# Layer 1's experts: low parts of the values' odd tiles made by GpSimd, ScalarE's high parts made ahead of the gelu

## The chip, the cores and the metric

The kernel runs on one core of one Trainium2 chip. The metric is the device time of one execution in microseconds (us). TensorE (PE, its weight loads PEld), VectorE (DVE), ScalarE (ACT), GpSimd (POOL) and the queues that start DMAs (SP above all) run programs of their own and meet at semaphores.

## The reference, cut to what matters

A two-layer diffusion backbone over 256 latent and 256 context tokens of width 1024. Each layer has a token mixer and then a product-key expert mixer, `peer_ffn`: every token picks 8 x 16 experts out of 16384 and sums gated values of them.

```python
def chunk(h):
    q = (h @ wq).reshape(t, PEER_HEADS, 2, PEER_DQ // 2)
    s = jnp.einsum('thpd,hpnd->thpn', q, sub_keys).astype(F32)
    ...
    gate = jax.nn.softmax(best_s, axis=-1)
    act = jax.nn.gelu(jnp.einsum('td,thkd->thk', h, u[idx]).astype(F32))
    return jnp.einsum('thk,thkd->td', (gate * act).astype(v.dtype), v[idx])
```

Only layer 1's experts are touched, and of the last layer only the 256 latent tokens count.

## The kernel before, in words

**Dense experts.** Of layer 1's 256 tokens, 192 are computed densely: all 16384 experts go by in 128 tiles j of 128 experts, and the gates (zero for experts not chosen) weigh the gelus. The other 64 tokens are computed by gathering: GpSimd starts 128 gathers (`G.indirect_dma_start`, line 2719), 64 of u for the scores and then 64 of v for the sums, one for each step, each of one chosen expert's row on each of the 128 partitions, into a ring of four slots (`RING_G`, `row_in`, `row_use`).

**One tile.** A tile has two slots, q = j % 2. SP loads u (line 698) and v (line 705), 512 KB each. fp32 products are made of three products of split parts: ScalarE copies u to `u_hi` in fp32r (line 1632), VectorE makes `u_lo = u - u_hi` (line 2349); the same for v with `v_hi` (line 1711) and `v_lo` (line 2376), and for the weights p with `p_hi` (lines 1714, 1715) and `p_lo` (line 2378). TensorE's `scores` (lines 1172, 1174, 16 matmuls) give the scores in PSUM, VectorE's reduce (line 2359) adds their two halves, ScalarE makes the gelu (line 1704), VectorE multiplies gates and gelus (line 2374, the product), and TensorE's `outputs` (lines 1235, 1247, 10 matmuls) add p times v to PSUM.

**Orders written out by hand.** TensorE: scores j+1, outputs j, scores j+2, and so on. VectorE in step j: reduce j, u_lo j+1, product j, v_lo j, p_lo j, then the work on one gather (score, line 2408, or weighted sum, line 2414), and every eight steps small copies (lines 2504, 2511). ScalarE in step j: u_hi j+1, gelu j, v_hi j, p_hi j. GpSimd, while the tiles go by: gathers alone, each waiting for its ring slot. SP: u of the tile after next, then v, then gates.

**Two stretches.** The first 24 tiles (`KA`) have their scores and gelus made earlier and stored (with GpSimd's subtractions at line 2685), so in their steps (here stretch A) VectorE has only product, v_lo, p_lo and row, and TensorE only the outputs. The other 104 tiles make stretch B. Waits for v: `v_h[q]` counts v_hi, `v_l[q]` v_lo; TensorE's outputs and SP's next load of the slot wait for `v_l`, ScalarE's v_hi for the load and for `y_ac[q]`, the outputs two tiles back.

Of the kernel before, what the change touches and what calls it, by code (L numbers as in the profile page):

```python
# [18 lines left out]
ALU = mybir.AluOpType  # L19
ACT = mybir.ActivationFunctionType  # L20
# [22 lines left out]
RING_G = 4  # L43
# [11 lines left out]
NK = 128  # L55
# [4 lines left out]
KA = [24, 24]  # L60
# [7 lines left out]
HALF = P // 2  # L68
# [29 lines left out]
def build(nc, a):  # L98
    ctx = ExitStack()
    with ctx:  # L100
# [20 lines left out]
        v_hi, v_lo = v_parts[:, 0:2, :], v_parts[:, 2:4, :]  # L121
# [150 lines left out]
        v_h = [sem(f"v_high{i}") for i in range(2)]  # L272
# [73 lines left out]
        u_raw = ar(0, 2048, s=2, d=D)  # L346
# [1059 lines left out]
        def _(act):  # L1406
# [134 lines left out]
            def peer(p):  # L1541
# [87 lines left out]
                def high_u(q, N):  # L1629
                    act.wait_ge(u_in[q], 16 * N + 16)  # L1630
                    act.wait_ge(s_pe[q], N)
                    af_(u_hi[:, q, :], u_raw[:, q, :], ACT.Copy).then_inc(u_h[q], 1)  # L1632
# [58 lines left out]
                for at in range(4):  # L1691
# [4 lines left out]
                        weigh(0, last + 1)  # L1696
                    store(1, last, at, ND[p] // 64 - 1)

                def step(q, N, nq, nN, more=True, own=True, raw=v_raw, done=v_in, n_in=None):
                    if more:  # L1700
                        high_u(nq, nN)
                    if own and p:
                        act.wait_ge(s_sum[q], N + (SUMMED - N0 - K0 // 2 + 1))
                        af_(act_s[:, q, 0:ND[p]], act_s[:, q, 0:ND[p]], ACT.Gelu_apprx_tanh).then_inc(s_act[q], 1)
                    elif own:
                        act.wait_ge(s_pe[q], N + 1)
                        act.wait_ge(p_do[q], 1 + N)
                        af_(act_s[:, q, 0:ND[p]], banks[q][:, 0:ND[p]], ACT.Gelu_apprx_tanh).then_inc(s_act[q], 1)  # L1708
                    act.wait_ge(done[q], 16 * (N if n_in is None else n_in) + 16)
                    act.wait_ge(y_ac[q], 1 + N)  # L1710
                    af_(v_hi[:, q, :], raw[:, q, :], ACT.Copy).then_inc(v_h[q], 1)  # L1711
                    act.wait_ge(p_do[q], 1 + N + 1)
                    if p:
                        af_(p_two[:, q, 0:HALF], prod[:, q, 0:HALF], ACT.Copy)
                    af_(p_hi(p)[:, q, 0:ND[p]], prod[:, q, 0:ND[p]], ACT.Copy).then_inc(p_h[q], 1)
# [89 lines left out]
        def _(dve):  # L1805
# [362 lines left out]
            def peer(p, finish_rows):  # L2168
# [184 lines left out]
                def step(r, q, N, G, nq, nN, more=True, own=True, raw=v_raw):  # L2353


                    if own and p:
                        dve.wait_ge(s_pe[q], N + 1)
                        dve.wait_ge(p_do[q], 1 + N)
                        V.tensor_reduce(act_s[:, q, 0:ND[p]], banks[q][:, 0:2 * ND[p]].rearrange("p (x t) -> p t x", x=2), AX.X, ALU.add).then_inc(s_sum[q], 1)  # L2359
                    if more:  # L2360
                        low_u(nq, nN)
                    if own:
                        dve.wait_ge(s_act[q], 1 + N + 1)
                    else:
                        dve.wait_ge(act_in[r % 4], 16 * (p * (KA[0] // 4) + r // 4) + 16)
                    dve.wait_ge(p_l[q], 1 + N)
                    slot = (r // 4) % 2
                    if r % 4 == 0:
                        dve.wait_ge(gin_in[slot], G)
                    gates = gin[:, slot] if own or r >= 8 else gin_first[slot]  # L2370
                    if r % 4 == 0 and not own and r < 8:
                        dve.wait_ge(g_first, 2 * p + slot + 1)
                    weights, gelus = (x[:, 0:ND[p]].rearrange("p (c t) -> p c t", t=GCH) for x in (prod[:, q], act_s[:, q] if own else act_ring[r % 4]))
                    V.tensor_tensor(weights, gelus, gates[:, 0:ND[p] // GCH, (r % 4) // 2, :, r % 2], ALU.mult).then_inc(p_do[q], 1)  # L2374
                    dve.wait_ge(v_h[q], N + 1)
                    V.tensor_tensor(v_lo[:, q, :], raw[:, q, :], v_hi[:, q, :], ALU.subtract).then_inc(v_l[q], 1)  # L2376
                    dve.wait_ge(p_h[q], N + 1)
                    V.tensor_tensor(p_lo(p)[:, q, 0:ND[p]], prod[:, q, 0:ND[p]], p_hi(p)[:, q, 0:ND[p]], ALU.subtract).then_inc(p_l[q], 1)  # L2378

# [246 lines left out]
        def _(pool):  # L2626
# [18 lines left out]
            def peer(p):  # L2645
# [65 lines left out]
                else:  # L2711
                    pool.wait_ge(idx_ok, 2)
                    pool.wait_ge(g_out[0], 1 + 16 * (SPILLED[p][0] + SPILLS[p][0]))
                    pool.wait_ge(g_first, 4)
                    for x in range(2 * HALF):
                        c = x % RING_G
                        if x >= RING_G:
                            pool.wait_ge(row_use[c], USED + x // RING_G)
                        G.indirect_dma_start(rows[:, c, :], None,
                                             a["ug"].rearrange("l e d -> (l e) d") if x < HALF else a["v"].rearrange("l j i d -> (l j i) d"),  # L2720
                                             bass.IndirectOffsetOnAxis(ap=rowno[:, x // HALF, x % HALF:x % HALF + 1], axis=0)
                                             ).then_inc(row_in[c], 16)
                norms(LN_BASE[p], range(len(BLOCKS[p])))

            peer(0)
# [79 lines left out]
```

## Time and profile before

| | before |
|---|---|
| median of 3 runs | 2734.68 us (2733.04 to 2737.76) |
| span of the profiled execution | 2737.4 us |
| TensorE busy | 2605.7 us (95%) |
| VectorE busy | 2238.5 us (82%) |
| ScalarE busy | 1158.3 us (42%) |
| GpSimd busy | 867.7 us (32%) |
| layer 1's experts, stretch A | about 2150 to 2218 us of the span |
| layer 1's experts, stretch B | about 2231 to 2718 us of the span |

Only the span of the profiled execution is known, not a device time of its own; it lies within the spread of the three runs. A row of a timeline gives the start in us from the span's start, the length in us, engine, line, operation, what it writes and reads, and in brackets how long the engine was idle before it and what released it. Busy shares don't show waiting within an instruction: an instruction that is blocked after its start counts as busy.

### The profile page before, as it was taken

The page shows a single profiled execution, that of the slowest core. Times are in us where ns is not written, and L with a number is a line of the kernel's source. Part 1 is how long each engine was busy: PE and PEld are TensorE (multiplying, and loading weights), DVE is VectorE, ACT ScalarE, POOL GpSimd, SP SyncE. Part 2 cuts the span into 40 slices and gives each one's busy share as a digit, 9 for nine tenths or more (in the row PEclk, how much of TensorE's full clock was granted, in tenths as well). Part 3 has the DMA queues.
Part 4 walks back from the last instruction along what each step waited for, and adds up shares of the span by engine and source line. Part 5 has one row for each costly group of instructions (what it writes and reads, how often), then busy time and mean ns, then how long its engine had stood idle before and what let it go on. Part 6 is the DMA issues. An engine that isn't in the chain of part 4 may idle for free. (4 is left out here: it accounts for less than half of the span.)

```text
span 2737.4 us, 41447 instructions
## 1 busy us (share of the span) xinstructions
PE 2605.7 (95%) x14062; PEld 2257.5 (82%) x14062; DVE 2238.5 (82%) x4267; ACT 1158.3 (42%) x1916; POOL 867.7 (32%) x666
## 2 busy tenths in 40 slices
PE   7999999999989999999999999899999789999997
PEld 4788875899978899999999999775698668888886
DVE  5888886798878788888888888855488779999999
ACT  5333332333753333333333333315355546656664
POOL 0000001554852344443333333200487522111221
PEclk9999999999999999999999999999999999999999
DMA  6323232234799999998888889630356999999996
GB/s 273 123 77 130 78 137 103 92 128 163 214 328 372 331 336 333 337 340 316 310 307 309 312 307 313 226 116 1 139 160 186 347 349 356 365 337 366 358 359 233
DMA packets 247820, 682.14 MB, mean 249 GB/s; under 512 B 20172, under 2 KB 106804, under 8 KB 244020
## 3 DMA queue, kind: packets, MB, share of 16 engines
q1 hardware_dynamic: 192436, 479.73, 48.6%
q0 software_dynamic: 55296, 201.35, 20.6%
q8 instruction: 41, 0.67, 0.1%
q14 instruction: 47, 0.39, 0.0%
HBM read 635.08 MB, written 45.92 MB: 249 GB/s over the span
## 5 line engine op out<-in xcount | busy, mean ns | idle before, releaser
L1247 PE MATMUL bank<-v_parts,p_parts 128*128 128x512 f32 x3072 | 744.8, 393 | 8.4 <-DVE p_parts L2378 8.4
L1247 PEld LDWEIGHTS bank<-v_parts,p_parts 128*128 128x128 f32 x3072 | 578.8, 189 | 127.7 <-issue 8.1
L1182 PE MATMUL bank<-h_parts,u_hi 128*128 128x384 f32 (+1 forms) x2048 | 505.6, 330 | 1.8 <-DVE u_lo L2349 1.8
L1182 PEld LDWEIGHTS bank<-h_parts,u_hi 128*128 128x128 f32 x2048 | 367.0, 188 | 10.7 <-DVE u_lo L2349 2.7
L2376 DVE TENSOR_TENSOR v_parts<-arena,v_parts 128x1024 fp32r<-128x1024 f32 x256 | 313.5, 1225 | 49.6 <-ACT v_parts L1711 47.1
L1182 PE MATMUL bank<-h_parts,u_lo 128*128 128x384 f32 (+1 forms) x1024 | 337.7, 330 | 0.0
L1711 ACT ACTIVATE v_parts<-arena 128x1024 fp32r<-128x1024 f32 x256 | 269.2, 1051 | 76.6 <-PE bank L1247 63.2
L2708 POOL DMA_INDIRECT arena<-in_v,arena x128 | 196.7, 1537 | 321.2 <-DVE arena L2398 297.4
L1708 ACT ACTIVATE arena<-bank 128x384 f32<-128x384 f32 x104 | 51.1, 491 | 554.6 <-PE bank L1182 549.1
L2349 DVE TENSOR_TENSOR u_lo<-arena,u_hi 128x1024 fp32r<-128x1024 f32 x208 | 253.5, 1219 | 18.0 <-ACT u_hi L1632 16.4
L2708 POOL DMA_INDIRECT arena<-in_ug,arena x128 | 177.8, 1389 | 265.8 <-DVE arena L2391 239.7
L1172 PE MATMUL bank<-h_parts,u_hi 128*128 128x384 f32 x832 | 247.2, 362 | 13.6 <-DVE u_lo L2349 13.5
L1632 ACT ACTIVATE u_hi<-arena 128x1024 fp32r<-128x1024 f32 x208 | 219.4, 1055 | 76.9 <-DMA arena<-in_u 76.3
L2374 DVE TENSOR_TENSOR arena<-arena 128x384 f32<-128x384 f32 (+1 forms) x256 | 117.1, 458 | 119.8 <-ACT arena L1708 104.5
L1174 PE MATMUL bank<-h_parts,u_lo 128*128 128x192 f32 x832 | 210.0, 252 | 0.0
L1182 PEld LDWEIGHTS bank<-h_parts,u_lo 128*128 128x128 f32 x1024 | 192.7, 188 | 0.0
L1172 PEld LDWEIGHTS bank<-h_parts,u_hi 128*128 128x128 f32 x832 | 158.1, 190 | 24.2 <-issue 10.9
L2398 DVE SCALAR_TENSOR_TENSOR arena<-arena 128x1024 f32<-128x1024 f32 x128 | 164.1, 1282 | 6.8
L1235 PE MATMUL bank<-v_parts,p_parts 128*128 128x512 f32 x512 | 146.5, 408 | 21.5 <-DVE p_parts L2378 21.5
L907 PE MATMUL bank<-h_parts,u_hi 128*128 128x512 f32 x512 | 164.5, 402 | 2.2 <-DVE u_lo L1844 2.2
L1174 PEld LDWEIGHTS bank<-h_parts,u_lo 128*128 128x128 f32 x832 | 160.7, 193 | 3.2
L1226 PE MATMUL bank<-arena 128*128 128x128 f32 x1152 | 144.4, 286 | 14.2 <-DVE arena L2331 13.9
(345 smaller groups left out, 4613.8 us busy)
## 6 DMA issues: line engine op xcount, KB each, us to landing
arena<-in_u SPq DMA_DIRECT2D x256, 512.0 KB
arena<-in_v SPq DMA_DIRECT2D x256, 512.0 KB
arena<-in_wm SPq DMA_DIRECT2D x80, 512.0 KB
arena<-in_wst SPq DMA_DIRECT2D x19, 2048.0 KB, 8.3
gate_scratch<-arena SPq DMA_DIRECT2D x18, 2048.0 KB, 8.7
arena<-gate_scratch SPq DMA_DIRECT2D x30, 768.0 KB
arena<-in_whd SPq DMA_DIRECT2D x8, 2560.0 KB, 9.1
arena<-gate_scratch SPq DMA_DIRECT2D x30, 384.0 KB
```

The source lines that it names most:

```text
L907: last = mm(out, w[:, k, :], x, start=(k == 0 and i == 0), stop=(k == KT - 1 and i == 2))
L1172: mm(banks[q][:, 0:2 * n_t].rearrange("p (x t) -> p x t", x=2), high[:, q, col], h_parts[:, :, k, DS[p]], start=(k == 0), stop=(k == KT - ...
L1174: last = mm(banks[q][:, n_t:2 * n_t], low[:, q, col], h_hi[:, k, DS[p]], start=False, stop=(k == KT - 1), skip_group_check=True)
L1182: last = mm(banks[q][:, 0:ND[p]], w[:, q, col], h[:, k, DS[p]], start=(n3 == 0), stop=(n3 == 3 * KT - 1))
L1235: mm(banks[4 + half][:, :], p_two[:, q, :], y[:, q, 512 * half:512 * half + 512], start=(first and i == 0), stop=(final and i == 1))
L1247: last = mm(banks[2 + 2 * b + half][:, :], x[:, q, at:at + P], y[:, q, col], start=(first and i == 0), stop=(final and i == 2))
L1632: af_(u_hi[:, q, :], u_raw[:, q, :], ACT.Copy).then_inc(u_h[q], 1)
L1711: af_(v_hi[:, q, :], raw[:, q, :], ACT.Copy).then_inc(v_h[q], 1)
L2349: V.tensor_tensor(u_lo[:, q, :], u_raw[:, q, :], u_hi[:, q, :], ALU.subtract).then_inc(u_l[q], 1)
L2376: V.tensor_tensor(v_lo[:, q, :], raw[:, q, :], v_hi[:, q, :], ALU.subtract).then_inc(v_l[q], 1)
L2398: V.scalar_tensor_tensor(y_tok, rows[:, x % RING_G, :], p16[:, x:x + 1], y_tok, ALU.mult, ALU.add).then_inc(row_use[x % RING_G], 1)
L2708: G.indirect_dma_start(rows[:, c, :], None, a["ug"].rearrange("l e d -> (l e) d") if x < PH * TOPK else a["v"].rearrange("l j i d -> (l j ...
```

## The change

For odd tiles of layer 1 the subtraction v_lo leaves VectorE's step and is done by GpSimd, in its loop over the gathers. For all tiles of layer 1 ScalarE's v_hi moves from behind the gelu to ahead of it. GpSimd's first four gathers come ahead of the loop as before; in iteration j it subtracts (odd j) and then starts the gathers whose slots come free by that step. Layer 0 is unchanged.

```diff
+                def high_v(q, N, raw, done, n_in):
+                    act.wait_ge(done[q], 16 * (N if n_in is None else n_in) + 16)
+                    act.wait_ge(y_ac[q], 1 + N)
+                    af_(v_hi[:, q, :], raw[:, q, :], ACT.Copy).then_inc(v_h[q], 1)
+
                 def step(q, N, nq, nN, more=True, own=True, raw=v_raw, done=v_in, n_in=None):
                     if more:
                         high_u(nq, nN)
+                    if p:
+                        high_v(q, N, raw, done, n_in)
                     if own and p:
                         act.wait_ge(s_sum[q], N + (SUMMED - N0 - K0 // 2 + 1))
                         af_(act_s[:, q, 0:ND[p]], act_s[:, q, 0:ND[p]], ACT.Gelu_apprx_tanh).then_inc(s_act[q], 1)
...
-                    act.wait_ge(done[q], 16 * (N if n_in is None else n_in) + 16)
-                    act.wait_ge(y_ac[q], 1 + N)
-                    af_(v_hi[:, q, :], raw[:, q, :], ACT.Copy).then_inc(v_h[q], 1)
+                    if not p:
+                        high_v(q, N, raw, done, n_in)
...
-                    dve.wait_ge(v_h[q], N + 1)
-                    V.tensor_tensor(v_lo[:, q, :], raw[:, q, :], v_hi[:, q, :], ALU.subtract).then_inc(v_l[q], 1)
+                    if not (p and q):
+                        dve.wait_ge(v_h[q], N + 1)
+                        V.tensor_tensor(v_lo[:, q, :], raw[:, q, :], v_hi[:, q, :], ALU.subtract).then_inc(v_l[q], 1)
...
-                    for x in range(2 * HALF):
+
+                    def gather(x):
                         c = x % RING_G
                         if x >= RING_G:
                             pool.wait_ge(row_use[c], USED + x // RING_G)
...
+                    for x in range(RING_G):
+                        gather(x)
+                    x = RING_G
+                    for j in range(NK):
+                        if j % 2:
+                            raw = u_raw if j < KA[p] and j % 4 >= 2 else v_raw
+                            pool.wait_ge(v_h[1], PAIRS * p + j // 2 + 1)
+                            G.tensor_tensor(v_lo[:, 1, :], raw[:, 1, :], v_hi[:, 1, :], ALU.subtract).then_inc(v_l[1], 1)
+                        while x < min(2 * HALF, j + RING_G + 1 if j < KA[p] else j + RING_G):
+                            gather(x)
+                            x += 1
```

## Rows read from the trace of the kernel before

**Rows 1.** Windows of 10 us: PE, PEld, DVE, ACT, POOL busy (count), PEclk, DMA share, GB/s.

```profile
2180.00:2190.00 10.00, 9.22 (x38) 6.46 (x36) 10.00 (x19) 5.31 (x12) 6.90 (x4) 1.00 1.03 402
...
2360.00:2370.00 10.00, 10.00 (x61) 9.20 (x60) 10.00 (x16) 6.49 (x12) 1.88 (x2) 1.00 0.99 366
```

**Rows 2.** Timeline of one step in stretch B, all engines: start us, us, engine, line.

```profile
2400.76 0.35 DVE L2374 TENSOR_TENSOR arena<-arena 128x192 f32<-128x192 f32 x1
...
2401.10 1.23 DVE L2376 TENSOR_TENSOR v_parts<-arena,v_parts 128x1024 fp32r<-128x1024 f32 x1
...
2401.26 0.33 PE L1172 MATMUL bank<-h_parts,u_hi 128*128 128x384 f32 x1
...
2401.31 0.35 ACT L1715 ACTIVATE p_parts<-arena 128x192 fp32r<-128x192 f32 x1
...
2402.24 0.35 DVE L2378 TENSOR_TENSOR p_parts<-arena,p_parts 128x192 fp32r<-128x192 f32 x1
...
2402.51 1.22 DVE L2408 CUSTOM_DVE_ANT_0 arena<-arena 128x1024 f32<-128x1024 f32 x1
...
2403.71 0.56 DVE L2359 TENSOR_REDUCE arena<-bank 128x192 f32<-128x384 f32 x1
...
2404.01 0.94 POOL L2719 DMA_INDIRECT arena<-in_ug,arena  x1 [3.55 <-DVE arena L2408]
...
2404.18 1.22 DVE L2349 TENSOR_TENSOR u_lo<-arena,u_hi 128x1024 fp32r<-128x1024 f32 x1
...
2405.81 0.33 PE L1172 MATMUL bank<-h_parts,u_hi 128*128 128x384 f32 x1
```

**Rows 3.** VectorE's timeline (two reduces), then the chain of waits (u_lo eight steps apart).

```profile
2353.19 0.55 DVE L2359 TENSOR_REDUCE arena<-bank 128x192 f32<-128x384 f32 x1
...
2357.68 0.55 DVE L2359 TENSOR_REDUCE arena<-bank 128x192 f32<-128x384 f32 x1
...
2349.16 1.22 DVE u_lo L2349
...
2386.15 1.22 DVE u_lo L2349
```

**Rows 4.** GpSimd and VectorE at once: timelines at 469 and 2057 us, groups by shape.

```profile
469.06 2.36 POOL L2674 TENSOR_TENSOR v_parts<-arena,v_parts 128x1024 fp32r<-128x1024 f32 x1 [17.18 <-DVE u_lo L2148]
...
468.90 1.28 DVE L2040 TENSOR_TENSOR arena<-bank,arena 128x512 f32<-128x512 f32 x2
470.29 2.21 DVE L2065 SCALAR_TENSOR_TENSOR arena<-arena 128x1024 f32<-128x1024 f32 x1
...
475.75 1.23 DVE L2065 SCALAR_TENSOR_TENSOR arena<-arena 128x1024 f32<-128x1024 f32 x1
...
2057.08 6.09 POOL L2685 TENSOR_TENSOR v_parts<-arena,v_parts 128x1024 fp32r<-128x1024 f32 x2 [0.29 <-ACT v_parts L1598]
...
L2265 DVE TENSOR_TENSOR arena<-arena 128x1024 bf16<-128x1024 bf16 x1 | 2.8, 2764 | 0.0
...
L2265 DVE TENSOR_TENSOR arena<-arena 128x1024 bf16<-128x1024 bf16 x1 | 0.7, 692 | 0.0
```

**Rows 5.** Line 2685, GpSimd's subtraction of the value parts: ns min/median/max.

```profile
L2685 POOL TENSOR_TENSOR v_parts<-arena,v_parts x24: 2373/2402/3290, 572.8 to 2070.6; 128x1024 fp32r<-128x1024 f32 x24
```

**Rows 6.** Stretch A, timelines of VectorE, GpSimd and ScalarE.

```profile
2150.21 0.35 DVE L2374 TENSOR_TENSOR arena<-arena 128x192 f32<-128x192 f32 x1
...
2150.57 1.95 POOL L2719 DMA_INDIRECT arena<-in_ug,arena  x1 [5.73 <-DVE arena L2408]
...
2153.03 0.35 DVE L2374 TENSOR_TENSOR arena<-arena 128x192 f32<-128x192 f32 x1
...
2223.61 1.06 ACT L1632 ACTIVATE u_hi<-arena 128x1024 fp32r<-128x1024 f32 x1 [7.53 <-DMA arena<-in_u]
```

**Rows 7.** ScalarE's timeline in stretch B, a step in which v comes late.

```profile
2262.80 1.06 ACT L1632 ACTIVATE u_hi<-arena 128x1024 fp32r<-128x1024 f32 x1 [1.17 <-DMA arena<-in_u]
...
2265.45 1.06 ACT L1711 ACTIVATE v_parts<-arena 128x1024 fp32r<-128x1024 f32 x1 [0.81 <-DMA arena<-in_v]
```

## Prediction, made before the changed kernel was built or run

> **What bounds the kernel now.** I read the share of each engine by stretch first, then one step of the loop on all engines in order of time, then the chain of waits, and last every place where GpSimd and VectorE ran at once. "Step" is one expert tile j of layer 1 as VectorE walks it: reduce (L2359), u_lo (L2349), product (L2374), v_lo (L2376), p_lo (L2378), row work (L2408 or L2414).
>
> Layer 1's experts fall into two stretches. Stretch A, 2150 to 2218 us, runs 24 tiles whose scores were made earlier. Stretch B, 2231 to 2718 us, runs the 104 others. In B's window both PE and DVE stand at 10.00 of 10 us, with DMA at 0.99 [rows 1], so busy time alone can't say who leads. The order of time can. The first score matmuls of two neighbouring steps start at 2401.26 and 2405.81, 4.55 us apart [rows 2]. VectorE, when it has fallen behind, goes from reduce to reduce in 4.49 us (2353.19 to 2357.68) [rows 3]. So VectorE could do 4.49 and is held at 4.55: TensorE paces B, VectorE is 0.06 behind it. Eight steps take 36.99 us (u_lo at 2349.16 and 2386.15) [rows 3], which is 8 x 4.55 = 36.40 plus 0.59 that VectorE's small copies at the turn of the loop cost. A pair of tiles thus takes 36.99 / 4 = 9.25 us. In A a step takes 2.82 us at its fastest (products at 2150.21 and 2153.03), all of it VectorE work [rows 6], and DMA is at 1.03 of its engines with 402 GB/s [rows 1]: VectorE and the DMA are level, and ScalarE then waits 7.53 us for u at the end of A [rows 6].
>
> **The change part by part.** Pieces of VectorE's step, start to start [rows 2]: reduce 0.47 (2403.71 to 2404.18), product 0.34, v_lo 1.14, p_lo 0.27, row work 1.20; what is left of 4.55 is u_lo, 1.13.
>
> (a) Removed: VectorE's v_lo of 64 odd tiles, 1.14 us each, 73 us of VectorE time. With GpSimd costing nothing, this would gain little. TensorE keeps its 4.55 in B. The turn of the loop falls after an even tile, so its 0.59 stays also. In A the DMA is at its rate. And p_lo must still wait for ScalarE's p_hi, which ends 0.55 after the product (2401.31 + 0.35 against 2400.76 + 0.35) [rows 2]; today v_lo fills that time, in an odd step it becomes idle time of 0.6.
>
> (b) Moved: ScalarE's v_hi ahead of the gelu. Its wait for TensorE's outputs of tile j-2 is over before the scores of j are, as TensorE does them in that order; no cost there. Its wait for v's DMA now stands ahead of the gelu, and behind it the product. Mostly v has landed; in a late case u_hi starts at 2262.80 and v_hi at 2265.45 on its DMA [rows 7], 1.6 us past u_hi's end. Bounds 0 to 1.6 us a step, nearest to 0 because only that kind of step waits, and slower steps give the DMA more time. I take 0.
>
> (c) Added: 64 GpSimd subtractions of 128x1024 with fp32r output. Price: the same form (line 2685) takes 2.40 us in the median [rows 5]. GpSimd has room (two gathers of 0.94 us in 9.1 us, [rows 2]), so its busy time isn't the cost. What decides is what VectorE can do meanwhile. In the trace GpSimd's 2.36 us subtraction starts at 469.06, ends at 471.42. VectorE's L2065, with two inputs in SBUF, starts inside it at 470.29 and takes 2.21 instead of the 1.23 it takes later: it ends at 472.50, 1.08 after GpSimd. L2040 just before, with one input in PSUM, is not stretched (two in 1.28) [rows 4]. In the second case GpSimd has two subtractions in 6.09 us, 1.29 more than 2 x 2.40, and VectorE's 128x1024 add between them takes 2764 ns, against 692 [rows 4]: who waits first goes next, and nothing overlaps. So the two engines exclude each other for whole instructions, as long as VectorE's has two SBUF inputs. Of the step only the reduce has its input in PSUM. u_lo, product, v_lo, p_lo and row work all have two inputs in SBUF.
>
> The Trainium skill, page "SBUF — State Buffer", section "Who interferes with whom", says the same: the two share one port pair, under an exclusive lock against a VectorE operation with two SBUF inputs. By it no 2.40 us of GpSimd hides under VectorE. Rows 4 agree. The page infers, though, that a tensor_tensor doesn't hold up descriptor generation; a gather that starts within v_lo takes 1.95 us, against 0.94 [rows 2, 6], so here it does wait, or the reading of its row numbers does. The gathers in the sum below start while VectorE waits for p_hi or runs the reduce, so they count 0.94 by either.
>
> (d) The place in GpSimd's queue. In B, v_lo(j) stands behind the gather of row j+2, which waits for the row work that ends step j-1. The gather starts 0.30 after that end (2404.01 against 2403.71) and takes 0.94 [rows 2], so v_lo(j) can begin from 1.24 us into step j on; v_hi(j) is done by then. VectorE is in u_lo then, 0.47 to 1.60. GpSimd's turn comes at 1.60 and lasts to 4.00. The product ends near 4.25; p_hi 0.55 later, 4.80; p_lo from 4.86; row work from 5.13; the next reduce at 6.33. The even step stays 4.52. The pair is 10.85 us, and the turn of the loop, 0.75 of VectorE time when nothing else leads, adds 0.75 / 4 = 0.19: 11.04. If instead the product slips in first, GpSimd runs 1.95 to 4.35 over the wait for p_hi, the odd step is 5.85, the pair 10.4 to 10.6. Least possible: all two-input pieces of a pair in a row, 4.08 + 2.94, plus 2.40, plus one reduce not covered, 0.47: 9.9. TensorE needs 9.10 of the pair and isn't the limit any more. I take 10.94, near the first, since rows 4 show that the waiting engine goes next. Excess 10.94 - 9.25 = 1.69, over 52 pairs +88 us; bounds 0.65 x 52 = +34 and 1.79 x 52 = +93.
>
> Behind v_lo(j) GpSimd has the gather of row j+3, and VectorE's row work waits for that three steps later, so the wait for v_hi that GpSimd gains costs nothing in B. SP reloads an odd v slot when v_lo is done, 4.0 us into the step, where it was 3.1; its next u load is queued behind and isn't due before the next u_lo: nothing. TensorE asks for v_lo(j) when scores j+1 are done, at 4.55 at the earliest: nothing.
>
> In A the odd step loses 1.14, waits 0.55 for p_hi, and shares VectorE's time with 2.40 of GpSimd. v_lo stands behind the gather after the even step's row work, which starts 0.36 past it [rows 6]: ready at 1.3, when VectorE has begun its odd row work (0.34 + 0.55 + 0.06 + 0.27 = 1.2). That lasts to 2.35, GpSimd's turn to 4.75, then an even step of 2.82: 7.6 us a pair; with TensorE's outputs and the next v_hi chained behind v_lo, 7.7. Before: ScalarE is done with A at 2223.61 - 7.53 = 2216.08 [rows 6], 0.9 past the last product, so 22 steps take 2215.2 - 2150.2 = 65.0 us, 5.9 a pair. Excess 1.8 x 11.5 = +20, of which the wait for u at the end gives back some 3 to 4 (the DMA has caught up): +17. Bounds: two-input pieces alone, 2.82 + 1.68 + 2.40 = 6.9, so +8 after the give-back; 9 a pair where VectorE's stream keeps GpSimd out, +32.
>
> A late DMA in B hides under longer steps: -3. Sum 88 + 17 - 3 = +102. The sum was made on the profiled execution, span 2737.4, which lies 0.1% above the median of 2734.7 and within the spread of its runs; I add it to the median: 2837 us.
>
> **The rivals.**
> R1, the exclusion costs less: the pieces interleave with almost no idle time, B at +34 and A at +8, about 2777, up to 2785. For it: the waits are for ScalarE, which might run ahead. Against: p_lo's wait is a real dependency, 0.55 behind the product [rows 2].
> R2, not slower: GpSimd's subtraction and these VectorE operations run side by side. Then VectorE's odd step is 4.49 - 1.14 + 0.6 = 3.95, below TensorE's 4.55, and B changes by nothing but part of the turns, 13 x 0.59 = 7.7 us at most. Time 2727 to 2735. It decides if these operations, with other operands than those of rows 4, escape the exclusion. Against it: rows 4, twice.
> R3, without exclusion but with v late ahead of the gelu [rows 7]: 0.1 us on each of 104 steps, +10, 2745.
> R4, the forecast plus TensorE's clock lost in A: the outputs have 5120 of the 9728 columns that fill 4.55 us in B, so I estimate 2.4 us a tile, 4.8 of 7.7 us a pair, in pieces. A's granted clock is 1.00 now, at 2.4 of 2.82 [rows 1]. At half of it (1.2 GHz) a pair is 9.6, 1.9 x 11.5 = +22 on top: 2859.
>
> **How the numbers follow.** Forecast 0.75, R4 0.07, R1 0.08, R2 0.06 (half of it faster, half the same), R3 0.04 (half of it the same, half slower). About 0.2%, 5.5 us, is what a measurement of this kernel can tell from no change. Faster 0.03, same 0.05, slower 0.92. The forecast's own bounds run from 2734.7 + 34 + 8 - 3 = 2774 to 2734.7 + 93 + 32 = 2860, and R4 with A at +17 + 22 and B at its upper bound to 2867; R2 and R3 are left out below. I give 2775 to 2870, rounded.
>
> **What would show it.** Right: in B, line 2376 with half its count; GpSimd's new line near 2.4 us or longer; the product of odd tiles stretched from 0.35 to about 2.7 us; a step length that alternates near 6.3 and 4.5; VectorE "busy" as now, since a blocked instruction counts as busy; TensorE down to some 85%, with waits for u_lo or p_lo. If u_lo is stretched instead, GpSimd's turn came within the reduce: same mechanism, pair near 10.5. Wrong: product and u_lo unstretched (R2); steps of 4.55 throughout with ScalarE waiting for v ahead of the gelu (R3); granted clock under 1 in A (R4).

## The result, and the profile after

The changed kernel takes 2855.16 us in the median, the kernel before 2734.09 us beside it: a ratio of 1.0443 (95% interval 1.0428 to 1.0457), 121 us more. The forecast was 2837 us, range 2775 to 2870. The profiled execution of the changed kernel has a span of 2853.0 us, against 2737.4 before.

Where the 121 us lie, measured between the same instructions of both traces: from the second product of stretch A to the first reduce of B 95.16 us after and 80.38 before (+14.8), from the first to the last reduce of B 586.45 and 483.14 (+103.3). What lies ahead of that is 2.5 us shorter after, in these two executions; the three make the 115.6 us between the spans. (The profiled execution of before lies 3 us above its median.)

The page's groups first (columns as in [rows 4], last lines: busy us, mean ns, idle time ahead and what ended it):

```profile
L1172 PE MATMUL bank<-h_parts,u_hi 128*128 128x384 f32 x832 | 266.6, 383 | 59.3 <-DVE u_lo L2355 59.3
...
L2355 DVE TENSOR_TENSOR u_lo<-arena,u_hi 128x1024 fp32r<-128x1024 f32 x208 | 297.6, 1431 | 15.1 <-ACT u_hi L1632 13.6
...
L2383 DVE TENSOR_TENSOR v_parts<-arena,v_parts 128x1024 fp32r<-128x1024 f32 x192 | 234.5, 1221 | 42.8 <-ACT v_parts L1702 42.7
...
L2739 POOL TENSOR_TENSOR v_parts<-arena,v_parts 128x1024 fp32r<-128x1024 f32 x64 | 165.2, 2581 | 19.2 <-ACT v_parts L1702 17.8
```

VectorE's v_lo has 192 instructions, 64 of them gone from layer 1; GpSimd has the 64, at 2.58 us in the mean. The line to stop at is u_lo: 1431 ns in the mean over 208, where one takes 1.22 us in [rows 2]. And TensorE's score matmuls waited 59.3 us for it over the span (13.6 before). Three kinds of odd step in B explain this. (A turn of GpSimd is below one stretch in which its subtraction holds SBUF and a VectorE instruction stands still for it; the turn of the loop is VectorE's return to the start of its loop, every eight steps.) Timelines of VectorE, GpSimd and TensorE, one step of each kind (reduce L2365, u_lo L2355, product L2380, p_lo L2385; GpSimd's gather L2727 and v_lo L2739):

```profile
2281.34 0.55 DVE L2365 TENSOR_REDUCE arena<-bank 128x192 f32<-128x384 f32 x1
2281.69 0.94 POOL L2727 DMA_INDIRECT arena<-in_ug,arena  x1 [3.46 <-DVE arena L2415]
2281.81 1.21 DVE L2355 TENSOR_TENSOR u_lo<-arena,u_hi 128x1024 fp32r<-128x1024 f32 x1
2282.65 2.63 POOL L2739 TENSOR_TENSOR v_parts<-arena,v_parts 128x1024 fp32r<-128x1024 f32 x1
2282.94 2.55 DVE L2380 TENSOR_TENSOR arena<-arena 128x192 f32<-128x192 f32 x1
...
2287.49 0.55 DVE L2365 TENSOR_REDUCE arena<-bank 128x192 f32<-128x384 f32 x1
...
2338.02 0.22 DVE L2511 COPY arena<-arena 128x8 f32 x1 [0.25 <-DVE arena L2415]
2338.04 0.94 POOL L2727 DMA_INDIRECT arena<-in_ug,arena  x1 [3.46 <-DVE arena L2415]
2338.49 0.56 DVE L2365 TENSOR_REDUCE arena<-bank 128x192 f32<-128x384 f32 x1 [0.25 <-issue]
2338.97 3.49 DVE L2355 TENSOR_TENSOR u_lo<-arena,u_hi 128x1024 fp32r<-128x1024 f32 x1
2339.00 2.37 POOL L2739 TENSOR_TENSOR v_parts<-arena,v_parts 128x1024 fp32r<-128x1024 f32 x1
...
2342.59 0.65 PE L1172 MATMUL bank<-h_parts,u_hi 128*128 128x384 f32 x1 [2.77 <-DVE u_lo L2355]
...
2346.74 0.56 DVE L2365 TENSOR_REDUCE arena<-bank 128x192 f32<-128x384 f32 x1 [1.93 <-PE bank L1174]
...
2548.75 1.21 DVE L2355 TENSOR_TENSOR u_lo<-arena,u_hi 128x1024 fp32r<-128x1024 f32 x1
...
2549.59 2.90 POOL L2739 TENSOR_TENSOR v_parts<-arena,v_parts 128x1024 fp32r<-128x1024 f32 x1
2549.88 0.35 DVE L2380 TENSOR_TENSOR arena<-arena 128x192 f32<-128x192 f32 x1
...
2550.80 1.90 DVE L2385 TENSOR_TENSOR p_parts<-arena,p_parts 128x192 fp32r<-128x192 f32 x1 [0.58 <-ACT p_parts L1721]
```

In the first step GpSimd's subtraction starts while u_lo runs and goes next; the product, 0.35 long, takes 2.55, and the step 6.15 (2281.34 to 2287.49). In the second VectorE's copy at the turn of the loop has held the reduce back; GpSimd's gather is done by 2338.98, its subtraction goes ahead of u_lo, which takes 3.49. TensorE has nothing else to do, waits 2.77 us, and the next reduce waits 1.93 us for its scores: a step of 8.25. In the third the product slips in, and p_lo takes 1.90.

TensorE's clock after such a wait, in windows (columns as in [rows 1]):

```profile
2338.50:2342.50 4.00, 1.32 (x6) 0.75 (x4) 4.00 (x3) 0.37 (x1) 2.84 (x2) 1.00 0.95 351
2342.50:2345.00 2.50, 2.41 (x9) 2.42 (x10) 1.73 (x4) 2.24 (x4) 0.00 (x0) 0.53 0.63 157
2345.00:2347.00 2.00, 2.00 (x10) 1.94 (x10) 0.27 (x1) 0.17 (x1) 0.96 (x1) 0.73 1.10 387
2347.00:2350.00 3.00, 3.00 (x18) 2.67 (x17) 3.00 (x5) 1.64 (x4) 0.00 (x0) 1.00 0.60 190
...
2388.00:2390.50 2.50, 2.50 (x17) 2.50 (x18) 1.54 (x5) 2.41 (x4) 0.11 (x1) 1.00 0.68 167
```

The granted clock is 0.53 in the 2.5 us behind the wait, close to the lower of its two levels (1.2 of 2.4 GHz), and back at 1.00 some 5 us later. The scores run through the slow part. What this costs can be read from two steps with the same turn ahead of u_lo: in the one that starts at 2383.80 TensorE waits 2.72 us, up to 2387.90, the clock stays at 1.00 behind it (last window), and the step takes 6.70 us, against 8.25 here. Of the 18 odd steps with a stretched u_lo the clock falls to 0.50 in 13, which take 8.2 us in the mean, and stays at 1.00 in five, which take 6.7.

Taken over all of B, from VectorE's timeline, reduce to reduce (odd steps that are followed by a whole even step, 51 in each kernel):

| what GpSimd's turn stretched | steps | mean odd step, us |
|---|---|---|
| before: nothing | 51 | 4.61 |
| after: u_lo, first step behind a turn of the loop | 12 | 8.10 |
| after: u_lo, elsewhere | 6 | 7.20 |
| after: product | 20 | 6.17 |
| after: p_lo | 12 | 5.61 |

(In one more step the turn had begun in the step before, and u_lo shows 0.4 us of it.) The excess over 4.61 is 12 x 3.49 + 6 x 2.59 + 20 x 1.56 + 12 x 1.00 = 100.6 us. The even steps behind these take 4.76 us in the mean in both kernels, so they add nothing; B's first step takes 8.00 us, where it took 5.37, and these 2.6 us are nearly all of what is left of B's 103.3.

Stretch A, VectorE and GpSimd:

```profile
2176.52 1.97 POOL L2727 DMA_INDIRECT arena<-in_ug,arena  x1 [1.64 <-DVE arena L2415]
...
2178.99 0.34 DVE L2380 TENSOR_TENSOR arena<-arena 128x192 f32<-128x192 f32 x1
2179.34 0.94 POOL L2727 DMA_INDIRECT arena<-in_ug,arena  x1 [0.85 <-DVE arena L2415]
2179.91 2.96 DVE L2385 TENSOR_TENSOR p_parts<-arena,p_parts 128x192 fp32r<-128x192 f32 x1 [0.57 <-ACT p_parts L1721]
2180.30 2.35 POOL L2739 TENSOR_TENSOR v_parts<-arena,v_parts 128x1024 fp32r<-128x1024 f32 x1
```

Here 11 of the 12 turns fall on p_lo. The odd products at 2163.41, 2171.18 and 2178.99 are 7.8 us apart. Before, 21 steps from the second product (2150.21) to the last but one (2215.19) take 65.0 us, which is 6.2 a pair.

### The profile page after: what moved, and what is told of

Its sections match the earlier page's. It is cut to its first block and busy times, and to the rows that moved or that the text cites. A ratio compares the mean times of both kernels' runs of the same rounds, so it can differ in the third digit from the quotient of the medians.

```text
span 2853.0 us, 41447 instructions
## 1 busy us (share of the span) xinstructions
PE 2644.4 (93%) x14062; PEld 2274.6 (80%) x14062; DVE 2302.8 (81%) x4203; ACT 1151.0 (40%) x1916; POOL 1030.7 (36%) x730
## 5 line engine op out<-in xcount | busy, mean ns | idle before, releaser
L1247 PE MATMUL bank<-v_parts,p_parts 128*128 128x512 f32 x3072 | 747.0, 393 | 8.7 <-DVE p_parts L2385 8.7
L1182 PEld LDWEIGHTS bank<-h_parts,u_hi 128*128 128x128 f32 x2048 | 367.5, 189 | 10.9 <-DVE u_lo L2355 2.9
L1172 PE MATMUL bank<-h_parts,u_hi 128*128 128x384 f32 x832 | 266.6, 383 | 59.3 <-DVE u_lo L2355 59.3
L2355 DVE TENSOR_TENSOR u_lo<-arena,u_hi 128x1024 fp32r<-128x1024 f32 x208 | 297.6, 1431 | 15.1 <-ACT u_hi L1632 13.6
L2383 DVE TENSOR_TENSOR v_parts<-arena,v_parts 128x1024 fp32r<-128x1024 f32 x192 | 234.5, 1221 | 42.8 <-ACT v_parts L1702 42.7
L2380 DVE TENSOR_TENSOR arena<-arena 128x384 f32<-128x384 f32 (+1 forms) x256 | 163.8, 640 | 118.6 <-ACT arena L1715 104.3
L1172 PEld LDWEIGHTS bank<-h_parts,u_hi 128*128 128x128 f32 x832 | 166.3, 200 | 84.0 <-DVE u_lo L2355 44.6
L1174 PE MATMUL bank<-h_parts,u_lo 128*128 128x192 f32 x832 | 217.3, 261 | 0.0
L1235 PE MATMUL bank<-v_parts,p_parts 128*128 128x512 f32 x512 | 153.7, 424 | 52.6 <-DVE p_parts L2385 51.4
L2385 DVE TENSOR_TENSOR p_parts<-arena,p_parts 128x384 fp32r<-128x384 f32 (+1 forms) x256 | 161.4, 631 | 39.4 <-ACT p_parts L1721 39.4
L1182 PEld LDWEIGHTS bank<-h_parts,u_lo 128*128 128x128 f32 x1024 | 192.9, 188 | 0.0
L2739 POOL TENSOR_TENSOR v_parts<-arena,v_parts 128x1024 fp32r<-128x1024 f32 x64 | 165.2, 2581 | 19.2 <-ACT v_parts L1702 17.8
L1174 PEld LDWEIGHTS bank<-h_parts,u_lo 128*128 128x128 f32 x832 | 169.6, 204 | 1.9
```

The source lines that it names most:

```text
L1172: mm(banks[q][:, 0:2 * n_t].rearrange("p (x t) -> p x t", x=2), high[:, q, col], h_parts[:, :, k, DS[p]], start=(k == 0), stop=(k == KT - ...
L1174: last = mm(banks[q][:, n_t:2 * n_t], low[:, q, col], h_hi[:, k, DS[p]], start=False, stop=(k == KT - 1), skip_group_check=True)
L1182: last = mm(banks[q][:, 0:ND[p]], w[:, q, col], h[:, k, DS[p]], start=(n3 == 0), stop=(n3 == 3 * KT - 1))
L1235: mm(banks[4 + half][:, :], p_two[:, q, :], y[:, q, 512 * half:512 * half + 512], start=(first and i == 0), stop=(final and i == 1))
L1247: last = mm(banks[2 + 2 * b + half][:, :], x[:, q, at:at + P], y[:, q, col], start=(first and i == 0), stop=(final and i == 2))
L2355: V.tensor_tensor(u_lo[:, q, :], u_raw[:, q, :], u_hi[:, q, :], ALU.subtract).then_inc(u_l[q], 1)
```

## The experiments

The theory (T) is that GpSimd's subtraction and VectorE's two-input instructions take turns in SBUF, one whole instruction after the other, and, once the trace of after was read, that the price of a turn depends on which VectorE instruction it stands ahead of. Rivals: ScalarE's new order is the cost (V), waiting for GpSimd's result is (D), the place of the turn makes no difference (P, C).

| run | us | ratio to before (95% interval) | B, first to last reduce |
|---|---|---|---|
| before (medians of its rounds) | 2734 to 2735 | | 483.1 |
| after | 2855.2 | 1.0443 (1.0428 to 1.0457) | 586.5 |
| 1 ScalarE's order alone | 2734.8 | 1.0001 (0.9992 to 1.0010) | 484.0 |
| 2 GpSimd's part alone | 2808.3 | 1.0272 (1.0257 to 1.0288) | 537.6 |
| 3 no odd v_lo at all | 2729.5 | 0.9975 (0.9966 to 0.9984) | 479.1 |
| 4 GpSimd behind the product | 2813.0 | 1.0292 (1.0277 to 1.0308) | 541.5 |
| 5 64 subtractions added to before | 2830.8 | 1.0350 (1.0333 to 1.0367) | 565.5 |
| 6 64 memsets added to before | 2734.8 | 0.9999 (0.9989 to 1.0008) | 482.4 |
| 7 64 copies added to before | 2782.8 | 1.0180 (1.0163 to 1.0197) | 522.0 |
| 8 GpSimd behind the reduce | 2814.4 | 1.0290 (1.0273 to 1.0308) | 544.5 |
| 9 before without the turn's copies | 2727.7 | 0.9974 (0.9964 to 0.9984) | 475.3 |
| 10 a wait ahead of u_lo, one too low | 2855.4 | 1.0440 (1.0421 to 1.0459) | 581.6 |
| 11 after without the turn's copies | 2807.1 | 1.0273 (1.0256 to 1.0290) | 538.2 |
| 12 all turns ahead of u_lo | 2960.4 | 1.0820 (1.0785 to 1.0854) | 693.5 |

**1 and 2: each half of the change alone.** Run 1 keeps ScalarE's part, run 2 GpSimd's (from the changed kernel; in run 1 the loop over the gathers and VectorE's v_lo are those of before):

```diff
-                    if not (p and q):
-                        dve.wait_ge(v_h[q], N + 1)
-                        V.tensor_tensor(v_lo[:, q, :], raw[:, q, :], v_hi[:, q, :], ALU.subtract).then_inc(v_l[q], 1)
+                    dve.wait_ge(v_h[q], N + 1)
+                    V.tensor_tensor(v_lo[:, q, :], raw[:, q, :], v_hi[:, q, :], ALU.subtract).then_inc(v_l[q], 1)
...
```

```diff
-                    if p:
-                        high_v(q, N, raw, done, n_in)
...
-                    if not p:
-                        high_v(q, N, raw, done, n_in)
+                    high_v(q, N, raw, done, n_in)
```

> Only ScalarE's half of the change: v_hi ahead of the gelu for all tiles of layer 1, every v_lo still made by VectorE, GpSimd with gathers alone. Theory T (the whole cost comes from GpSimd's subtraction shutting VectorE out): no difference from the kernel before, 2734 plus or minus 6 us; steps in stretch B of 4.55 to 4.6 us. Rival V (v's load, now awaited ahead of the gelu, delays the product): 2740 to 2750 us, with idle time of ScalarE ahead of v_hi put down to the load of v, and the gelu behind it late.

> Only GpSimd's half of the change: it makes v_lo of layer 1's odd tiles, and ScalarE's v_hi stays behind the gelu. Theory T: most of the 121 us are there without the new order; 2815 to 2865 us. As v_hi then ends later in the step, GpSimd's turn comes in the product or p_lo rather than in u_lo, so a pair of tiles in stretch B may be some 0.3 us shorter than with v_hi ahead: the lower half of that range. Rival V (the new order of ScalarE is what costs): below 2760 us.

Run 1 gives 2734.8 us: the order alone costs nothing. Its waits for v ahead of the gelu are there, 20.7 us in 400, and come out of slack:

```profile
ACT v_parts L1702 <- DMA arena<-in_v: 20.7, 71, 1.0
```

Run 2 gives 2808.3, a little under the expected range. So the halves don't add: 0 and 73 us alone, 121 together. In run 2 all 52 of B's turns stand ahead of p_lo, as v_hi ends later and GpSimd starts 2.0 us into the step; the odd step is 5.71 us. VectorE's groups by shape, 2300 to 2700 us:

```profile
L2382 DVE TENSOR_TENSOR p_parts<-arena,p_parts 128x192 fp32r<-128x192 f32 x77 | 94.6, 1229 | 22.6 <-ACT p_parts L1718 22.6
L2352 DVE TENSOR_TENSOR u_lo<-arena,u_hi 128x1024 fp32r<-128x1024 f32 x77 | 93.3, 1211 | 0.0
```

u_lo is back at 1211 ns, and p_lo carries it all: 1229 ns in the mean, with 352 before.

**3: what the relief is worth.** VectorE makes only one column of v_lo in odd tiles:

```diff
-                    V.tensor_tensor(v_lo[:, q, :], raw[:, q, :], v_hi[:, q, :], ALU.subtract).then_inc(v_l[q], 1)
+                    w_lo = 1 if p and q else D
+                    V.tensor_tensor(v_lo[:, q, 0:w_lo], raw[:, q, 0:w_lo], v_hi[:, q, 0:w_lo], ALU.subtract).then_inc(v_l[q], 1)
```

> The kernel before, but VectorE makes only 1 of the 1024 columns of v_lo in layer 1's odd tiles (the other columns of the low part are left out), and GpSimd makes none. It measures what VectorE's relief is worth if nothing is paid for it. Theory T, with TensorE setting the pace in stretch B and the loads in stretch A: nothing to 8 us less than before, 2726 to 2735 us, as the turn of the loop, 0.59 us in eight steps, may hide. Rival W (VectorE sets the pace in stretch B): each odd step shorter by 0.5 us or more, 52 of them, 2700 to 2708 us.

2729.5 us, ratio 0.9975 (0.9966 to 0.9984), some 6 us less: 73 us taken off VectorE, and 6 of them in the time. VectorE now waits 18.1 us for TensorE's scores and 19.0 for p_hi in 400 us of B. This is about all that the change could have won with a GpSimd that cost nothing.

**4 and 8: GpSimd's turn moved.** Run 4 lets it wait for the product of the tile, run 8 for the reduce:

```diff
                             pool.wait_ge(v_h[1], PAIRS * p + j // 2 + 1)
+                            pool.wait_ge(p_do[1], PAIRS * p + j // 2 + 2)
                             G.tensor_tensor(v_lo[:, 1, :], raw[:, 1, :], v_hi[:, 1, :], ALU.subtract).then_inc(v_l[1], 1)
```

```diff
                             pool.wait_ge(v_h[1], PAIRS * p + j // 2 + 1)
+                            if j >= KA[p]:
+                                pool.wait_ge(s_sum[1], j // 2 + (SUMMED - KA[p] // 2 + 1))
                             G.tensor_tensor(v_lo[:, 1, :], raw[:, 1, :], v_hi[:, 1, :], ALU.subtract).then_inc(v_l[1], 1)
```

> The changed kernel, but GpSimd's subtraction also waits until the product of the same tile is done, so that its 2.4 us begin while VectorE waits for ScalarE's p_hi (0.58 us) and never stand ahead of u_lo. Theory T (whole instructions exclude each other, and what matters is which VectorE instruction GpSimd's turn stands before): no u_lo longer than 1.3 us, p_lo stretched to some 2 us instead; a pair of tiles in stretch B of 10.4 to 10.6 us instead of 11.2; 2815 to 2830 us, still slower than the kernel before by 80 or more. Rival P (the place of the turn doesn't matter, each of the 64 turns costs its whole 2.4 us less the 1.14 removed, or the new dependence makes it worse): 2850 us or more.

> The changed kernel, but in stretch B GpSimd's subtraction also waits for the reduce of the same tile, so that it asks for SBUF while VectorE is in u_lo and gets its turn between u_lo and the product: the place that the sum of the prediction was made for. Theory T (the place of the turn sets its price; what the sum missed is that a third to half of the turns stood ahead of u_lo): every odd product stretched to about 2.6 us, no u_lo above 1.3, pair 10.9 us plus 0.1 to 0.2 for the turn of the loop, 2830 to 2845 us. Rival C (the sum was low for another reason, the lower granted clock or late loads): the time stays at 2850 to 2860 us with a pair of 11.2.

Run 4: 2813.0 us, 42 less than after, by one more wait and not one instruction fewer. All 52 turns stand ahead of p_lo, odd step 5.84 us. One of them:

```profile
2353.78 2.41 POOL L2740 TENSOR_TENSOR v_parts<-arena,v_parts 128x1024 fp32r<-128x1024 f32 x1 [0.81 <-DVE arena L2380]
2354.21 2.19 DVE L2385 TENSOR_TENSOR p_parts<-arena,p_parts 128x192 fp32r<-128x192 f32 x1 [0.58 <-ACT p_parts L1721]
```

Run 8: 2814.4 us, below the expected 2830 to 2845. No u_lo is stretched, as expected, but of 51 turns only 29 stand ahead of the product (6.16 us a step) and 22 ahead of p_lo (5.59). So the rival that the place doesn't matter falls, and my expectation of one fixed place falls too. In the steps of after shown above, GpSimd's subtraction starts 0.84 us behind the start of u_lo, at 2282.65 and again at 2549.59, and in the first it goes ahead of the product, in the second behind it.

Taken over all of B, the traces sort these turns. In B's first 40 steps, where the row work makes scores, every turn that doesn't stand ahead of u_lo stands ahead of the product (14 in after, 20 in run 8). In the later steps, where it makes sums, subtractions that start 0.66 to 0.76 us behind u_lo go ahead of the product (6 in after), and those at 0.83 to 0.86 behind it (11 in after, 21 in run 8). The start in the row isn't the moment that decides, either: in after 7 subtractions start 0.22 to 0.23 us behind u_lo and u_lo still waits for them; in run 8, where the subtraction waits for the reduce first, 10 start at 0.23 and u_lo goes through. What does sort after's turns is the gather just ahead of the subtraction on GpSimd. The u_lo that starts 0.39 us or more behind the gather's start is stretched, 18 of 18; the one that starts 0.30 us or less behind it, or ahead of it, never, 32 of 32. With no subtraction behind it a gather does nothing of the kind: in the kernel before 11 u_lo's of B start 0.44 to 0.93 us behind a gather's start, and each takes 1.21 or 1.22 us. Why the scores' steps differ from the sums' stays open.

**5, 6 and 7: what of a GpSimd instruction shuts VectorE out.** To the kernel before, a subtraction on a spare piece of SBUF is added at the places of v_lo (run 5); in run 6 it is a memset, in run 7 a copy:

```diff
+                    for j in range(NK):
+                        if j % 2:
+                            spare = ar(7168, 1024)
+                            pool.wait_ge(v_h[1], PAIRS * p + j // 2 + 1)
...
+                            G.tensor_tensor(spare, spare, spare, ALU.subtract).then_inc(qw_l, 1)
```

```diff
-                            G.tensor_tensor(spare, spare, spare, ALU.subtract).then_inc(qw_l, 1)
+                            G.memset(spare, 0.0).then_inc(qw_l, 1)
```

```diff
-                            G.tensor_tensor(spare, spare, spare, ALU.subtract).then_inc(qw_l, 1)
+                            G.tensor_copy(spare, spare).then_inc(qw_l, 1)
```

> The kernel before, with all its VectorE and ScalarE work, plus 64 subtractions of GpSimd of 128x1024 fp32 elements on a spare piece of SBUF, at the places where the changed kernel makes v_lo. Their result is used by nobody. Theory T (each takes SBUF away from VectorE for its 2.4 us): in stretch B an odd step of 4.49 + 2.40 = 6.9 us, pair 11.4 + turn 0.19, excess over 9.25 of 2.3, by 52 = +122; in stretch A 2.4 by 11.5, less 4 at its end, = +24; 2870 to 2890 us. Rival D (the time goes by who makes v_lo: what waits for GpSimd's result is what costs): these wait for nothing and nobody waits for them, so 2734 plus or minus 8 us.

> As the run with 64 extra subtractions, but GpSimd writes a constant into the spare 128x1024 piece (a memset, no input) instead of subtracting. Theory T in its wide form (any SBUF work of GpSimd shuts out a VectorE instruction with two SBUF inputs): slower by about 64 times the memset's own duration, which the run shows, and VectorE instructions stretched by as much. Narrow form (only GpSimd's reading of SBUF does it): 2734 plus or minus 8 us, no VectorE instruction stretched.

> As the run with 64 extra subtractions, but GpSimd copies the spare 128x1024 piece onto itself (one input) instead of subtracting. Theory T in its wide form (any SBUF work of GpSimd): slower by about 64 times the copy's own duration, which the run shows. Narrow form (only GpSimd's instructions with two SBUF inputs shut VectorE out): 2734 plus or minus 8 us.

GpSimd's durations of the three, min/median/max in ns (run 5, 6, 7):

```profile
L2737 POOL TENSOR_TENSOR arena<-arena x64: 1982/2930/2932, 2149.0 to 2805.3; 128x1024 f32<-128x1024 f32 x64
```

```profile
L2737 POOL MEMSET arena<- x64: 951/956/984, 2151.6 to 2715.2; 128x1024 f32 x64
...
2350.80 1.23 DVE L2379 TENSOR_TENSOR v_parts<-arena,v_parts 128x1024 fp32r<-128x1024 f32 x1
2350.83 0.95 POOL L2737 MEMSET arena<- 128x1024 f32 x1 [1.48 <-ACT v_parts L1702]
```

```profile
L2737 POOL COPY arena<-arena x64: 1041/2091/2097, 2147.8 to 2758.1; 128x1024 f32<-128x1024 f32 x64
...
2352.33 1.23 DVE L2379 TENSOR_TENSOR v_parts<-arena,v_parts 128x1024 fp32r<-128x1024 f32 x1
2352.36 2.09 POOL L2737 COPY arena<-arena 128x1024 f32<-128x1024 f32 x1 [0.68 <-ACT v_parts L1702]
2353.47 1.19 DVE L2381 TENSOR_TENSOR p_parts<-arena,p_parts 128x192 fp32r<-128x192 f32 x1
```

The memset runs wholly within VectorE's v_lo, and both take what they take alone. The copy, 1.04 us at its shortest, is there at the same point and takes 2.09: it waits for v_lo to end, and then p_lo waits for it. So for these instructions reading SBUF is what excludes, with one input or with two; writing alone doesn't. The wide form of T (any SBUF work) falls, and so does D: nobody waits for the results of runs 5 and 7, and they cost 97 and 49 us. Gathers that come late behind the added work aren't the cost either: VectorE waits for no gather in B, neither in after nor in runs 5 and 7. The Trainium skill, page "SBUF — State Buffer", section "Who interferes with whom", says just this: a VectorE instruction with two SBUF inputs contends with a GpSimd instruction that reads SBUF, not with one that only writes it. Runs 6 and 7 agree, 0 us against 49.

Run 5 missed its 2870 to 2890: this subtraction takes 1.98 us at its shortest, not 2.40, and its turn stands ahead of p_lo, so a turn costs B 82.3 / 52 = 1.58 us.

**9 and 11: the turn of the loop.** VectorE's copies of 8 weights (and likewise of 8 scores) are split in two halves that are made where nothing waits for them, in the kernel before (9) and in the changed one (11):

```diff
-                        dve.wait_ge(row_use[RING_G - 1], 2 * n + USED)
-                        V.tensor_copy(p16[:, 0:8], p_tok[:, bass.ds(8 * n - 64, 8)]).then_inc(p_cols, 1)
-                        dve.wait_ge(p_cols, n + 1)
...
+                            if r == 2:
+                                dve.wait_ge(row_use[RING_G - 1], 2 * n + USED)
+                                V.tensor_copy(p16[:, 4:8], p_tok[:, bass.ds(8 * n - 60, 4)]).then_inc(p_cols, 1)
+                            if r == 6:
+                                dve.wait_ge(row_use[RING_G - 1], 2 * n + (USED + 1))
+                                V.tensor_copy(p16[:, 0:4], p_tok[:, bass.ds(8 * n - 56, 4)]).then_inc(p_cols, 1)
```

> The kernel before, with its work unchanged, but VectorE's small copies at the turn of the loop (8 scores or 8 weights at once, which wait for the row work to end) split into halves of 4 that are made in steps 2 and 6, when nothing waits for them. It asks whether the 0.59 us that eight steps of stretch B take beyond 8 x 4.55 are VectorE's copies. Theory K (they are: the copies delay u_lo, and TensorE's scores wait for it): 0.45 to 0.6 us less in eight steps, 13 times, 2726 to 2730 us. Rival L (TensorE's own loop turn takes that time): no difference, 2734 plus or minus 4 us.

> The changed kernel, with VectorE's copies at the turn of the loop split into halves of 4 in steps 2 and 6 (the same edit as in the run without the turn's copies). In the changed kernel 12 of the 18 odd steps in which u_lo was stretched follow such a turn: the copies hold the reduce back 0.8 us, GpSimd's gather is done by then, and its subtraction begins 0.64 us into the step, ahead of u_lo. Those 12 steps take 8.10 us in the mean, those in which the product is stretched 6.17. Theory T (the turn of the loop lets GpSimd in ahead of u_lo): the u_lo after a turn is no longer stretched, 12 x 1.9 = 23 us less, and 7 for the copies themselves as in the kernel before: 2820 to 2832 us. Rival C (something else decides which instruction GpSimd gets ahead of): only the 7 us of the copies, 2844 to 2852 us.

Run 9: 2727.7 us, ratio 0.9974 (0.9964 to 0.9984), 7 us less than the kernel before. Its window in B, TensorE busy throughout (98.81 of 100 before):

```profile
2300.00:2400.00 100.00, 100.00 (x571) 90.89 (x571) 99.99 (x160) 63.34 (x110) 20.61 (x22) 1.00 0.96 365
```

Run 11: 2807.1 us, 48 less than after, more than the 30 of T. B is 48.2 us shorter. Of 51 turns 2 stand ahead of u_lo (18 in after), 21 ahead of the product at 6.18 and 28 ahead of p_lo at 5.58. So the same copies that cost 7 us before cost some 48 when GpSimd has a long instruction waiting behind them. That p_lo now has 28 instead of 12 was not expected. It is one reason why the gain is more than 30: the odd steps give 35 us of B's 48. The even steps give 12 (4.53 us in the mean instead of 4.76), and the rest is B's first step.

**10 and 12: every turn ahead of u_lo.** In run 10 the count was one too low (v_l stands at 1 ahead of the first tile), so it asked for the odd tile before, long done, and the run repeats the changed kernel: 2855.4 us, 16 stretched u_lo. Run 12 has the right count:

```diff
                     if more:
+                        if own and p and q:
+                            dve.wait_ge(v_l[1], N + 2)
                         low_u(nq, nN)
```

> The changed kernel, but in odd steps of stretch B VectorE's u_lo waits for GpSimd's v_lo of the same tile, so that every turn of GpSimd stands ahead of u_lo, as only a part of them does in the changed kernel. Theory T with the place as the price (a turn ahead of u_lo delays TensorE's scores by 2.4 us, and the next reduce waits for these): odd steps of 6.9 to 7.5 us, pair 11.4 to 12.0, 2863 to 2892 us, TensorE under 88% busy in stretch B with a wait for u_lo in each odd step. Rival C (the place is not what raises the changed kernel above 2814): 2814 to 2855 us.

> The changed kernel, but in odd steps of stretch B VectorE's u_lo waits until GpSimd's v_lo of that tile is done, so that all of GpSimd's turns stand ahead of u_lo. Theory T: TensorE's scores wait for u_lo in every odd step, more than 2 us, and the granted clock falls below 1 behind such a wait; odd steps of 7.2 to 8.2 us as in those 18 of the changed kernel, 52 x (7.2 to 8.2 less 4.6) = 135 to 187 and 15 for stretch A: 2885 to 2936 us. Rival C (the place of the turn doesn't set its price): no more than 2865 us.

Run 12 gives 2960.4 us, 105 more than after and above the expected range. Its odd steps take 8.7 us in the mean (51 of them), and the granted clock falls to 0.50 in 46 of these. One of them, windows and timeline:

```profile
2354.00:2356.00 2.00, 0.33 (x2) 0.33 (x3) 1.49 (x2) 0.16 (x1) 0.28 (x1) 0.98 0.71 267
2356.00:2358.00 2.00, 2.00 (x9) 2.00 (x8) 1.50 (x3) 2.00 (x4) 0.00 (x0) 0.50 0.65 160
...
2351.91 2.37 POOL L2741 TENSOR_TENSOR v_parts<-arena,v_parts 128x1024 fp32r<-128x1024 f32 x1
2354.31 1.22 DVE L2355 TENSOR_TENSOR u_lo<-arena,u_hi 128x1024 fp32r<-128x1024 f32 x1 [2.35 <-POOL v_parts L2741]
...
2359.82 0.56 DVE L2365 TENSOR_REDUCE arena<-bank 128x192 f32<-128x384 f32 x1 [1.94 <-PE bank L1174]
```

So the same 64 subtractions cost 73 to 78 us ahead of p_lo (run 2 and run 4, each less its kernel before) and 226 where u_lo waits for their result. The 226 are more than the place of the turn alone: u_lo starts 2.9 us later in the odd step than in after, in the mean, and not 2.4, as it also waits for the gather that stands ahead of the subtraction on GpSimd.

## Why the prediction was right, and where its sum was off

The direction and the mechanism held: GpSimd's 64 subtractions read SBUF, and VectorE's two-input instructions stand still for them. R2 (side by side) falls with runs 5 and 7, R1 (cheap exclusion) with the size of the result, R3 (v late) with run 1. The two cases of [rows 4] had been read rightly. By its steps:

- (a) VectorE's relief gains little: right, 6 us (run 3), of which B has 4.1.
- (b) v_hi ahead of the gelu costs nothing: right alone (run 1, ratio 1.0001), wrong in company. It lets GpSimd start at 1.24 us into the step instead of 2.0, and so ahead of the product or u_lo: 2855.2 less 2808.3 = 47 us. The step asked only what waits for v, not which engine would use v_hi sooner.
- (c) Whole instructions exclude each other: right for what it was used for. It was put a little too dear: a product behind a turn takes 2.55, so 2.20 us longer, not 2.40.
- (d) The place: forecast between u_lo and product, with GpSimd able to begin from 1.24 us into the step. That is what 20 of 50 turns do (they start 1.24 into the step in the mean), and the step is 6.17 instead of the 6.33 of the sum. The other 30 stood elsewhere. The step that failed is "TensorE needs 9.10 of the pair and isn't the limit any more", and with it the 0.19 for the turn of the loop. VectorE's u_lo is what TensorE's scores wait for, and the next reduce waits for these; a turn ahead of u_lo is paid on that chain, and in 13 of 18 steps again in the clock behind TensorE's idle time (8.2 us against 6.7). And the turn of the loop is what lets GpSimd in there, 12 times of 18.
- The term of B was +88 and came out at +103.3. With the measured steps: all 50 at the forecast place would be 50 x 1.56 = 78; the 18 ahead of u_lo add 12 x 1.93 + 6 x 1.03 = 29; the 12 ahead of p_lo take off 12 x 0.56 = 7; with 2.6 for B's first step, 103. So two misses of opposite sign partly cancel: about -10 for the price and the number of the turns (1.56 us and 50, where the sum had 1.69 and 52), and +22 for their place. That the time came out within 1% is in part luck.
- The sign given for a stretched u_lo, a pair near 10.5, had it the wrong way round: an odd step with a stretched u_lo and the even one behind it take 12 to 13 us. I had counted VectorE's time alone.
- Stretch A: +17 forecast, +14.8 measured, pair 7.8 against 7.7. The pair before was misread: the 65.0 us from 2150.2 to 2215.2 are 21 steps, not 22, as one more product follows at 2225.84, so a pair took 6.2 and not 5.9, and the sum would have been 1.5 x 11.5 = 17, less the 3 to 4 at the end, +14. The instruction that stood still was p_lo, not the row work: the gather starts with the product's end, and GpSimd's v_lo 0.02 behind the gather, without the gap that the sum had.
- R4, the clock: it is granted lower in A (0.95 in 2160 to 2200 us, 1.00 before), but the +22 are not there. Where the clock did cost something is B, behind the waits for u_lo, where no rival had it.
- The late DMA (-3): ScalarE's wait for u fell from 45.5 to 2.3 us in 2300 to 2700 us. Whether that gave 3 us can't be told apart from the rest.

Open: why a subtraction that starts at the same point of u_lo goes ahead of the product in the steps with scores and behind it in those with sums.

## What to carry to other kernels

Work that goes from VectorE to GpSimd is not hidden work as long as GpSimd reads SBUF and VectorE's instructions have two inputs there: here 73 us of work were taken off VectorE and the time rose by 73 to 121 us, by which VectorE instruction the turn stood ahead of, and by 226 where u_lo was made to wait for GpSimd's result. Before such a move ask what the freed engine's time is worth with the work left out altogether (6 us here), and, for each VectorE instruction, which other engine waits for it, since the same 2.4 us cost least ahead of the one that is waiting anyway. A few small copies at the turn of a loop can decide that order; moving them was the one change that kept all of the work and took less time than the kernel before (2727.7 us, 7 less).

## What the runs showed of the hardware that was not expected

- GpSimd's memset of 128x1024 fp32 runs beside VectorE's two-input subtraction at no loss (956 ns), a copy of the same size doesn't (1041 alone, 2091 in the median).
- After TensorE had waited 2.77 us the granted clock was 0.53 for the next 2.5 us and 0.73 for 2 more. So a wait of 2.4 us from GpSimd made an odd step of 8.25 us, 3.7 longer than the 4.55 before. After a wait of 2.72 us in another such step it stayed at 1.00, and the step took 6.70 us.
- The order of the starts in the rows doesn't tell which engine goes first. With GpSimd's subtraction 0.84 us into u_lo, the product waited for it in the steps with scores and went ahead of it in those with sums. In 7 steps of after a u_lo that had started 0.22 us ahead of the subtraction waited for all of it; in run 8, with the subtraction held by a wait until 0.23 us into u_lo, 10 went through.
